# The second block's convolution input, computed with the weights stationary

### Which function is being tuned?

```python
h = rmsnorm(x, mix_pre_g[l])
(z, xbc, dt_raw, rq, rk, rv, rg, aq, ak, av, gate) = jnp.split(h @ w_in[l], offsets, axis=-1)
y_ssd = ssd_mixer(z, xbc, dt_raw, conv_w[l], conv_b[l], dt_bias[l], a_log[l], d_skip[l], ssd_norm_g[l])
...
def ssd_mixer(...):
    xbc = jax.nn.silu(causal_dwconv(xbc, conv_w, conv_b))
    xs, bm, cm = jnp.split(xbc, [SSD_D_INNER, SSD_D_INNER + SSD_GROUPS * SSD_STATE], axis=-1)
    dt = jax.nn.softplus(dt_raw + dt_bias)
    ...
    cb = jnp.einsum('bclgn,bcsgn->bcgls', cm, bm)
    y_diag = jnp.einsum('bcgjls,bcsgjp->bclgjp', cb[:, :, :, None] * lmat, xdt)
    ...
```

### What was edited?

A chunk of xbc becomes 256 columns, one unit of eight `kt` tiles. The weights become the stationary operand, in 128x128 tiles; what moves is, for the high weights, both parts of the rows (512 columns in two pieces of 256, by a view `xt_both` over `xt_hi` and `xt_lo`), and for the low weights the high part alone (256 columns). So the result comes out turned, its high and low sums in the two halves of a bank. ACT copies the low half to `padded`, DVE adds the high half and multiplies by the row factor, which PE has spread over the partitions by two transposes and ACT has copied to `factor`. The fourth tap is an activation from `padded`. The turning of `rows` is gone. There are six chunks instead of three on alternating pairs, so the pairs of br_a, z, gate_s, ys and br_s are exchanged.

The tables and SP's loads:

```diff
-     ("acs", 1), ("xbcT", 6), ("xsT", 4), ("cb", 2), ("mid", 2), ("turn_s", 4), ("turn_y", 4)],
+     ("rowsT", 1), ("acs", 1), ("xsT", 4), ("cb", 2), ("mid", 2), ("turn_s", 4), ("turn_y", 4)],
...
-     ("br_r", (0, 1)), ("gate_a0", (0,)), ("pv1", (1,)), ("gate_a1", (0,)), ("xbc", (1, 0, 1)), ("br_a", (0, 1)),
-     ("z", (0, 1)), ("gate_s", (0, 0)), ("ys", (1, 1)), ("br_s", (1, 0))],
+     ("br_r", (0, 1)), ("gate_a0", (0,)), ("pv1", (1,)), ("gate_a1", (0,)), ("xbc", (1, 0, 1, 0, 1, 0)),
+     ("br_a", (1, 0)), ("z", (1, 0)), ("gate_s", (1, 1)), ("ys", (0, 0)), ("br_s", (0, 1))],
...
-                chunks("w_in_2", 1024, 3)
+                for c in range(6):
+                    load(next(at), whole("w_in_2", l, 0, 1024 + 256 * c, 256, 8))
```

PE (the four small products of `acs` stay behind xbc):

```diff
+            def project_turned(block, l, name, i, pos):
+
+                pair, n = count("chunks", block, l, name, i)
+                slot, nu = unit_count(pos)
+                pe.wait_ge(unit_split[slot], nu + 1)
+                for j in range(2):
+                    pe.wait_ge(chunk_read[pair], n * 2 - 1 + j)
+                    tiles = [slice(kt * 256 + j * P, kt * 256 + (j + 1) * P) for kt in range(kd)]
+                    for kt in range(kd):
+                        nc.tensor.matmul(acc[2 * pair + j][:, :], w_hi[:, slot, tiles[kt]], xt_both[:, :, kt, :],
+                                         start=kt == 0, stop=False)
+                    for kt in range(kd):
+                        last = nc.tensor.matmul(acc[2 * pair + j][:, 0:2 * P], w_lo[:, pos % RAWS, tiles[kt]],
+                                                xt_hi[:, kt, :], start=False, stop=kt == kd - 1)
+                    last.then_inc(unit_used[slot], 1)
...
-                chunk("xbc", 0, 30)
-                chunk("xbc", 1, 32)
-                chunk("xbc", 2, 34)
+                bank, filled = fill(1, l, "rowsT")
+                for r in range(2):
+                    last = nc.tensor.transpose(bank[:, r * P:(r + 1) * P], rs[:, r:r + 1].broadcast_to([P, P]), ident[:, :])
+                last.then_inc(filled, 1)
+                for c in range(6):
+                    project_turned(1, l, "xbc", c, m + 30 + c)
...
-                turn_xbc(range(4))
...
-                turn_xbc((4, 5))
```

ACT:

```diff
-                through(34)
-                rows("xbc", 0, 31, S["rows"])
-                through(37)
-                rows("xbc", 1, 33, S["rows"])
-                through(39)
-                rows("xbc", 2, 35, S["rows"])
+                bank, n = count("work", 1, l, "rowsT")
+                act.wait_ge(work_filled[bank], n)
+                nc.scalar.copy(S["factor"], work[bank][:, 0:2 * P]).then_inc(work_read[bank], 1)
+
+                def low_halves_xbc(c):
+
+                    pair, _ = count("chunks", 1, l, "xbc", c)
+                    for j in range(2):
+                        slot, n = used_count(m + 30 + c, j)
+                        act.wait_ge(unit_used[slot], n)
+                        nc.scalar.copy(S["padded"][:, 2 * c + j, 3:2 * P + 3], acc[2 * pair + j][:, 2 * P:4 * P]) \
+                            .then_inc(low_taken, 1)
+
+                for c in range(6):
+                    through(33 + c)
+                    low_halves_xbc(c)
                 through(40)
...
+                def last_tap(i):
+
+                    act.wait_ge(rows_scaled_xbc, 6 * l + i + 1)
+                    for t in (2 * i, 2 * i + 1):
+                        last = nc.scalar.activation(S["conv"](t), S["padded"][:, t, 3:2 * P + 3], ACT.Copy,
+                                                    scale=vec[:, 88 + t:89 + t])
+                    last.then_inc(taps_ready, 1)
+
                 for i in range(4):
-                    take_xbc(i)
+                    last_tap(i)
...
                 for i in range(4, 6):
-                    take_xbc(i)
+                    last_tap(i)
```

DVE (between the two groups of `scaled_xbc` stands the softplus of dt, as before):

```diff
+                def scaled_xbc(c):
+
+                    pair, n = chunk_count(1, l, "xbc", c)
+                    x = S["padded"][:, 2 * c:2 * c + 2, 3:2 * P + 3]
+                    for j in range(2):
+                        dve.wait_ge(low_taken, 12 * l + 2 * c + j + 1)
+                        tt(x[:, j, :], acc[2 * pair + j][:, 0:2 * P], x[:, j, :], ALU.add).then_inc(chunk_read[pair], 1)
+                    dve.wait_ge(chunk_read[pair], n)
+                    tt(x, x, S["factor"].unsqueeze(1).broadcast_to([P, 2, 2 * P]), ALU.mult).then_inc(rows_scaled_xbc, 1)
+
+                scaled_xbc(0)
+                through(34)
+                scaled_xbc(1)
                 through(35)
+                scaled_xbc(2)
...
+                through(36)
+                scaled_xbc(3)
+                through(37)
+                scaled_xbc(4)
+                through(38)
+                scaled_xbc(5)
                 through(39)
...
-                    for i in (2 * g, 2 * g + 1):
-                        bank, n = count("work", 1, l, "xbcT", i)
-                        dve.wait_ge(work_read[bank], n + 1)
+                    dve.wait_ge(taps_ready, 6 * l + 2 * g + 2)
```

More of the change, by code:

```diff
@@ L145, in build @@
         h = sb("h", [P, 2, dm])
-        xt_hi = sb("xt_hi", [P, kd, 2 * P], F32R)
-        xt_lo = sb("xt_lo", [P, kd, 2 * P], F32R)
+        xt_both = sb("xt_both", [P, 2, kd, 2 * P], F32R)
+        xt_hi, xt_lo = (xt_both[:, i, :, :] for i in range(2))
         yt_hi = sb("yt_hi", [P, kd, 2 * P], F32R)
@@ L223, in build @@
                  kk=view(2048, 2, 2, P), kT=view(3072, 2, 2 * P), qT=view(8192, 8, 2 * P), gate=view(9728, 2, dm), e=places)
-        S = dict(rows=view(2048, 2, 1536), padded=view(5120, 12, 2 * P + 3), z=view(2048, 2, dm), cb=view(4096, 2, 3 * P),
+        S = dict(factor=view(2560, 2 * P), padded=view(5120, 12, 2 * P + 3), z=view(2048, 2, dm), cb=view(4096, 2, 3 * P),
                  conv=lambda t: view(11776 + 256 * t if t < 10 else 9216 + 256 * (t - 10), 2 * P),
@@ L274, in build @@
         probs_scaled = sem("probs_scaled")
+        low_taken = sem("low_taken")
         qk_turned = sem("qk_turned")
@@ L289, in build @@
         da_ready = sem("da_ready")
-        padded_ready = sem("padded_ready")
+        rows_scaled_xbc = sem("rows_scaled_xbc")
+        taps_ready = sem("taps_ready")
         conv_ready = sem("conv_ready")
@@ L1133, in mixer2 @@
                     .then_inc(filled, 1)
-                def turn_xbc(pairs):
-                    for i in pairs:
-                        bank, n = count("work", 1, l, "xbcT", i)
-                        pe.wait_ge(work_read[bank], n)
-                        transposes(bank, S["rows"], 2 * i * P).then_inc(work_filled[bank], 1)
                 pe.wait_ge(out_split, l + 1)
                 both("br_a", 0, 0, 36, yt)
-                pair, n = chunk_count(1, l, "xbc", 2)
-                pe.wait_ge(chunk_read[pair], n)
-                turn_xbc(range(4))
                 pair, n = chunk_count(1, l, "pv1")
@@ L1631, in mixer2 @@
                 gate(1, l, "gate_a1", 0, B["gate"][:, :, 512:1024], 6)
-                through(34)
-                rows("xbc", 0, 31, S["rows"])
-                through(37)
-                rows("xbc", 1, 33, S["rows"])
-                through(39)
-                rows("xbc", 2, 35, S["rows"])
-                through(40)
[L1640 to L1650, removed]
+                bank, n = count("work", 1, l, "rowsT")
[11 more added lines that the diff above has]
+                    low_halves_xbc(c)
+                through(40)
+                def last_tap(i):
[4 more added lines that the diff above has]
+                    last.then_inc(taps_ready, 1)
                 for i in range(4):
-                    take_xbc(i)
+                    last_tap(i)
                 through(41)
@@ L2261, in mixer2 @@
                 through(33)
-                nc.vector.memset(S["padded"][:, :, 0:3], 0.0).then_inc(padded_ready, 1)
+                mark(nc.vector.memset(S["padded"][:, :, 0:3], 0.0))
+                bank, n = count("work", 1, l, "rowsT")
+                dve.wait_ge(work_read[bank], n + 1)
+                def scaled_xbc(c):
[9 more added lines that the diff above has]
+                scaled_xbc(1)
                 through(35)
+                scaled_xbc(2)
                 dve.wait_ge(dt_exp_ready, l + 1)
```

### What does the profiler show before the change?

One profiled execution on the slowest core, in us unless ns is written; L12 is line 12 of the kernel. 1 busy time (PEld: TensorE's weight loads), 2 busy tenths in 40 slices (PEclk: granted clock), 3 DMA queues, 4 the chain that ended last, 5 costly groups with the idle time before them and its releaser, 6 DMA issues.

```text
span 2447.0 us, 30198 instructions
## 1 busy us (share of the span) xinstructions
PE 2435.7 (100%) x11570; PEld 2022.4 (83%) x11570; DVE 1896.2 (77%) x2991; ACT 1276.6 (52%) x1675; POOL 107.0 (4%) x128
## 2 busy tenths in 40 slices
PE   9999999999999999999999999999999999999999
PEld 7888888888888888888888888888888888888887
DVE  8777878878878787887657687877877666597876
ACT  5445654454456544544566665544544567564543
POOL 0000000000000000000100020000000100020000
PEclk9999999999999999999999999999999999999999
DMA  7775455556754565666654564665656644555663
GB/s 255 235 232 179 155 189 190 193 187 195 241 174 155 181 197 190 212 224 211 195 172 138 181 207 155 191 195 182 208 189 209 196 155 153 178 195 164 199 197 121
DMA packets 311534, 463.32 MB, mean 189 GB/s; under 512 B 18576, under 2 KB 208352, under 8 KB 311136
## 3 DMA queue, kind: packets, MB, share of 16 engines
q1 hardware_dynamic: 307424, 452.90, 56.9%
q10 hardware_dynamic: 3968, 8.49, 1.2%
HBM read 457.11 MB, written 4.23 MB: 189 GB/s over the span
## 4 chain that ended last, share of the span: by engine, by line
PE 99%; DMA 0%; ACT 0%; DVE 0%; SPq 0%; DVEq 0%; issue 0%; ACTq 0%
PE acc L701 54%; PE work L701 39%; PE work L708 1%; PE work L906 1%; PE acc L943 1%; PE work L924 1%; PE work L736 1%; PE acc L1193 0%; PE work L1092 0%; PE acc L736 0%; DMA raw<-ffn_w_dram 0%; PE acc L1192 0%; PE work L980 0%; PE work L785 0%; PE work L1160 0%; PE work L1053 0%
## 5 line engine op out<-in xcount | busy, mean ns | idle before, releaser
L1754 DVE TENSOR_TENSOR w_lo<-raw,w_hi 128x2048 fp32r<-128x2048 f32 (+1 forms) x416 | 947.9, 2284 | 307.7 <-ACT w_hi L1240 304.3
L1240 ACT CAST w_hi<-raw 128x2048 fp32r<-128x2048 f32 (+1 forms) x416 | 787.8, 1903 | 292.0 <-PE acc L701 108.2
L701 PE MATMUL work<-w_hi,xt_hi 128*128 128x512 f32 x1408 | 548.8, 390 | 3.1 <-DVE xt_lo L1785 3.1
L701 PE MATMUL work<-w_hi,xt_lo 128*128 128x512 f32 x1408 | 547.9, 389 | 0.0
L701 PE MATMUL work<-w_lo,xt_hi 128*128 128x512 f32 x1408 | 547.8, 389 | 0.0
L701 PE MATMUL acc<-w_hi,yt_hi 128*128 128x512 f32 x1088 | 428.7, 394 | 0.0
L701 PE MATMUL acc<-w_hi,yt_lo 128*128 128x512 f32 x1088 | 424.0, 390 | 0.0
L701 PE MATMUL acc<-w_lo,yt_hi 128*128 128x512 f32 x1088 | 423.5, 389 | 0.0
L1923 DVE STREAM_TRANSPOSE field<-field 32x128 f32<-32x128 f32 x1280 | 387.6, 303 | 19.1
L701 PE MATMUL acc<-w_hi,xt_hi 128*128 128x512 f32 (+2 forms) x864 | 335.6, 388 | 0.0
L701 PE MATMUL acc<-w_hi,xt_lo 128*128 128x512 f32 (+2 forms) x864 | 330.3, 382 | 0.0
(11 more groups left out here) (190 smaller groups left out, 1669.6 us busy)
## 6 DMA issues: line engine op xcount, KB each, us to landing
raw<-ffn_w_dram SPq DMA_DIRECT2D x262, 512.0 KB, 4.5
raw<-w_in_dram SPq DMA_DIRECT2D x208, 512.0 KB, 4.5
raw<-w_ffn_in_dram SPq DMA_DIRECT2D x176, 512.0 KB, 4.7
raw<-w_ffn_out_dram SPq DMA_DIRECT2D x88, 512.0 KB, 4.3
raw<-w_branch_dram SPq DMA_DIRECT2D x48, 512.0 KB, 4.4
raw<-w_out_dram SPq DMA_DIRECT2D x32, 512.0 KB, 4.4
bias<-b_gate_dram SPq DMA_DIRECT2D x10, 512.0 KB, 5.9
raw<-w_branch_pool_dram SPq DMA_DIRECT2D x8, 512.0 KB, 4.2
```

The costliest lines, as they stand in the source:

```text
L701: last = nc.tensor.matmul(out, x[:, kt, k], y, start=start and n == 0, stop=stop and n == 2)
L1240: nc.scalar.copy(w_hi[:, slot, 0:n], raw[:, at, 0:n]).then_inc(hi_split[slot], 1)
L1754: nc.vector.tensor_tensor(w_lo[:, at, 0:n], raw[:, at, 0:n], w_hi[:, slot, 0:n].bitcast(F32), ALU.subtract).then_inc(unit_split[slot], 1)
```

### How long did it take before?

| | us |
|---|---|
| median of 3 runs (lowest, highest) | 2449.23 (2449.08, 2450.24) |
| the profiled execution's own time | 2449.07 |
| its span, first to last instruction | 2447.0 |
| PE busy in the span | 2435.7 |
| PE's share of the chain that ended last | 99% |
| DVE, ACT, POOL busy | 1896.2, 1276.6, 107.0 |

### Did it help?

About level: a run takes 0.15% more time than it did.

The changed kernel takes 2453.03 us, median of 22 runs (2451.37 to 2457.63), against 2449.14 us for the kernel before (22 runs, 2448.99 to 2450.24): ratio 1.0015 [1.0009, 1.0021], 3.9 us or 0.16% more time. That is under the 0.2% that the prediction set as its bound, though the two sets of runs do not overlap. It lies inside the predicted range, 2.2 us above the point; five of the 22 runs lie above the range. The execution that was profiled took 2454.11 us with a span of 2452.3.

A forecast was written before the change was run, and what follows sets the result against it. PE's own work bounds the kernel, with DVE's chain only about 0.7 us ahead of need at `carried`. Lateness there in both layers gives 2449.07 + 1.05 + 0.63 = 2450.8 us; range 2445.5 to 2454.0, likeliest case 2448.8 to 2453.1.

The forecast's parts named there:

- The forecast's mechanism: At `carried` in both layers PE waits for DVE's scaling, starting 1.05 and 0.63 us later than before; chance 0.58.
- split 40: Start of DVE's long chain, claimed to come 0.86 us later through PE's added products and row-factor transposes.
- the third convolution: On DVE beside an earlier POOL, claimed to take 8.43 us instead of 7.12, and 8.09 instead of 6.76 in the second layer.
- After `carried` nothing is nearer, and the order of work is as before: Behind the wait at `carried`, no further time was added to the sum in either layer.
- a clock at half: PE's clock after a 2.8 us wait: no row showed it; at half it would cost more than the range holds.
- the pace of the turned products: In xbc, products of 512 columns at 0.2267 us and of 256 columns at 0.120 us, loads included.
- PE's balance: PE's work per layer: 0.64 us of products plus 0.22 of row-factor transposes less 2.62 of removed transposes, -1.76 us.
- The gain is kept: Rival: no wait or a short one at `carried`, so PE's saving stays, 2445.5 us; chance 0.18.
- Two pieces slower: Rival: in xbc the moving operand in two pieces costs 1.28 us per layer, 2453.4 us; chance 0.08.
- The loads exposed: Rival: the 48 added weight loads per layer in xbc are not hidden, 2 x 9.0 us more, 2468.8; chance 0.03.
- DVE held longer by POOL: Rival: in the third convolution each DVE and POOL pair takes 1.01 us, 2455.6 us in all; chance 0.09.
- The tight place of the fourth chunk: In xbc, DVE's additions there end at 1406.1, PE wants the banks at 1408.5, leaving 2.4 us.

The follow-up runs named there:

- Experiment 1: The changed kernel with DVE's first convolution moved ahead of split 40 and two of ACT's last taps ahead of cast 40; 2446.19 us, ratio 0.9988.
- 3: The changed kernel with POOL's subtractions held until the third convolution is done; 2447.34 us, ratio 0.9992.
- experiment 4: The kernel before with 18 of the 24 transposes of xbc left out in each layer; 2448.70 us, ratio 0.9998.
- experiment 5: The changed kernel with the old order of pairs kept in br_a, z, gate_s, ys and br_s; 2451.19 us, ratio 1.0010.
- experiment 2: The changed kernel with nine thrown-away products on PE ahead of the wait at `carried`; 2451.38 us, ratio 1.0009.
- experiment 7: The kernel before with DVE's whole scaling computed twice more ahead of the one that counts; 2453.22 us, ratio 1.0017.

### Why the prediction came out as it did

**The forecast's mechanism is right.** It said that PE would wait at `carried` for the scaling in both layers, and the first wait of PE on DVE stands there. By its own steps, in the first layer: split 40 at 1421.96 + 0.86 = 1422.82, measured 1423.01; the first convolution 0.70 us later than before, measured 1425.22 - 1424.41 = 0.81; the third 8.43 us long, measured 8.57; split 45 back at 2.29, measured 2.28; the scaling's end 1470.05, measured 1470.10; `carried` at 1470.15, measured 1470.16. In the second layer the third convolution was to take 8.09 us and takes 8.09, and `carried` was to fall behind by 0.63 more and falls behind by 0.68. Some small errors cancel in this: xbc ran longer, and the operations after the third convolution took 0.2 us less than assumed.

**Where the gain went.** Experiments 1 and 3 remove the wait in two independent ways, by DVE's earlier start and by POOL's later one, and each brings the time below that of before (all 11 runs of either lie under the lowest of the runs of before beside them, 2448.87); experiment 4 produces the wait from the saved transposes alone. So the transposes' time was not lost on PE: it stands in the wait, which is as long as it is because DVE starts 1.05 us later and POOL, set off by an earlier PE, falls on the third convolution.

**The step that was mis-sized** is the last one, "After `carried` nothing is nearer, and the order of work is as before", by which nothing was added behind the wait. The products behind it ran at half the clock: 1.78 us more per layer in the profiled execution, 1.67 of them the clock's by experiment 5. The prediction named a clock at half as what no row showed and gave it no term. Where it comes in both layers 3.56 us are added, which on 2450.8 is 2454.4, just above the range, as the prediction feared. Over the runs the median lies 2.2 us above the point and 1.65 above experiment 2. That it stayed inside the range was in part luck: the sum has nothing that says how often the clock falls.

**A term that was a little small** is the pace of the turned products. A half with eight products of 512 and eight of 256 columns takes 2.80 us (1383.44 to 1386.24) where 8 x 0.2267 + 8 x 0.120 = 2.77 were summed; xbc with the row factor takes 1414.17 - 1380.44 = 33.73 us, not 33.50. It is 0.23 us per layer, in the stretch of the 512 columns (1.84 against 1.81); whether the two pieces of the moving operand or the change of shape cause it was not taken apart. PE's balance is thus -1.53 us per layer, not -1.76: 2449.16 - 3.06 = 2446.1 without any wait. Experiment 1 comes near it with 2446.19, but not by PE alone, since 0.2 us of its gain lie outside the span.

**The rivals.** The gain is kept: not so; DVE's chain would have had to end 2.6 us earlier, which experiment 1 brings about. Two pieces slower: less than a fifth of the bound at most, 0.23 of 1.28 us per layer. The loads exposed: the 256-column products with their new loads run at (1386.24 - 1385.28) / 8 = 0.120 us, as those in the earlier trace rows do. DVE held longer by POOL: eight operations of POOL in 6.26 us are 0.78 each, near the 0.758 of the forecast and far from 1.01. The tight place of the fourth chunk held: its additions end at 1405.66, where 1406.1 was worked out, and no product of xbc waits for a bank.

**What stays open** is what decides whether the clock falls. It fell after waits of 2.55 and 2.09 us in the changed kernel's profile, and held after 2.58 us in that of experiment 5, after 1.89 at `carried` in that of experiment 7 and after the start's longest wait of 2.1 us in the kernel before. At the start of the program it fell in two other profiles, those of experiments 4 and 7, after waits of 1.81 and 1.89 us; in that of experiment 7 (PE's timeline, and the window behind it):

```profile
9.43 0.47 PE L701 MATMUL work<-w_hi,xt_hi 128*128 128x512 f32 x1 [1.89 <-DVE xt_lo L1785]
```

```profile
10.00:12.00 2.00, 1.86 (x5) 0.94 (x3) 1.59 (x3) 2.00 (x8) 0.00 (x0) 0.50 1.10 347
```

The length of the wait alone does not tell these apart. The spread of the changed kernel's runs, 6.3 us, fits a clock that falls in some and not in others. Each run's mean clock is on record and points the same way: in experiment 5 the five runs at 0.999 or more took 2449.5 to 2451.2 us, the six at 0.998 or less 2451.1 to 2456.1; of the changed kernel's runs the three at 0.997 or less took 2454.6 to 2457.6, all others 2451.4 to 2454.6, with 0.998 and 0.999 not told apart. How much of the spread is the clock's and how much comes from POOL's timing, as in experiment 5, is not shown.

### What carries over to other kernels?

Before work is taken off the bound engine, measure how far ahead of it the next engine's chain ends: here 0.7 us, so 3 us of saved products bought a wait. Look also where that chain itself waits for the bound engine, as at the masking here. Moving one group of the other engine's operations into a gap it already had brought the 3 us back. Ask also what the faster engine sets off: POOL was released by PE, came earlier, and landed on the operations that the chain hangs on. A wait of PE of two microseconds can cost more than its length, since the clock may fall behind it; removing such a wait can be worth more than the wait, and filling it with products that are thrown away kept the clock up (experiment 2).

### What did the runs show of the hardware?

In the changed kernel's profile the granted clock did not fall while PE was idle but after it had resumed: its mean is 1.00 over 1467 to 1470, 0.71 over 1470 to 1472, 0.50 over 1472 to 1474 and 0.94 over 1474 to 1476, at a price of 1.67 us against the same wait with the clock at 1.00 (experiment 5). DVE's operation with two operands in SBUF (0.424 us alone) and POOL's (1.77 / 3 = 0.59 alone) take 0.78 us as a pair when both run (6.26 / 8), less than the 1.01 of both in a row; DVE's split of 2048 columns takes 2.70 in place of 2.28 beside POOL. In xbc, products of 256 columns, each with a weight load of its own, came every 0.120 us.
